# Four modulation pieces moved from the router to the last output projection pieces of layer 0

### Which function is being tuned?

```python
def adaln_params(cond, w, b):
    m = jax.nn.silu(cond) @ w + b
    return jnp.split(m[:, None, :], 6, axis=-1)

# per layer, for the prompt and for the sample
h = modulate(x, norm_mix_w[i], m[0], m[1])
x = x + m[2] * mixer(h)                      # even layer: concat(y_ssd, y_att) @ w_out
x = x + m[5] * hier_moe(modulate(x, norm_ffn_w[i], m[3], m[4]), ...)

def hier_moe(h, w_rg, b_rg, w_re, b_re, w_gate, w_up, w_down):
    g_logit = t @ w_rg + b_rg; g_sel = argmax(g_logit)
    e_logit = (t @ w_re + b_re) of the selected group; top 2 of 4
    hg = t @ w_gate; hu = t @ w_up
    return (silu(hg) * hu * combine) @ w_down
```

### Which lines change?

Four of the eight pieces leave the router. Pieces 32 to 35 now stand between the output projection pieces 5, 6 and 7 and among the tails; 36 to 39 stay in the router. The order of the loads changes with it, and the modulation of unit 4 is turned and written one output piece earlier.

```diff
-                  + [("o", c) for c in range(4, 8)] + [("a", i) for i in range(32, 40)]
+                  + [("o", 4), ("o", 5), ("a", 32), ("o", 6), ("a", 33), ("a", 34), ("o", 7)] + [("a", i) for i in range(35, 40)]
...
                 out(4)
+                ada_turn(4)
                 out(5)
-                ada_turn(4)
                 pe.wait_ge(S("part_added"), 4)
                 tail(0)
                 tail(1)
+                ada(32)
                 out(6)
                 tail(2)
                 tail(3)
+                ada(33)
+                ada(34)
                 out(7)
-                for k in range(4, KT):
+                for k in range(4, KT - 2):
                     tail(k)
+                ada(35)
+                tail(6)
+                tail(7)
...
-                fill(32, 33)
+                fill(36, 37)
                 pe.wait_ge(S("parts_copied"), 2 * l + 2)
...
                 mm(pe, ps[:, 4, 64:128], C(ONES), FOLDB, True, True).then_inc(S("logits"), 1)
-                fill(33, 34)
                 pe.wait_ge(S("rstd_tok"), l + 1)
...
                 last.then_inc(S("rstd_all"), 1)
-                fill(34, 36)
+                fill(37, 38)
                 for n, g in enumerate(TOK_ORDER):
...
                     last.then_inc(S("htok_raw"), 1)
-                    if n == 1:
-                        fill(36, 37)
-                fill(37, 38)
...
                 add_out(4)
+                ada_mods(4)
                 add_out(5)
-                ada_mods(4)
                 add_out(6)
```

### What did one profiled run look like?

How to read it: one execution, slowest core, us unless ns; L and a number is a source line. 1 busy time by engine, 2 the same in 40 slices (tenths; PEclk the granted TensorE clock), 3 DMA queues, 4 the chain that set the end, 5 groups by cost and what they waited for, 6 DMA issues and landing times.

```text
span 1072.2 us, 13056 instructions
## 1 busy us (share of the span) xinstructions
PE 999.7 (93%) x5370; PEld 640.2 (60%) x5370; DVE 277.5 (26%) x556; ACT 196.4 (18%) x394; POOL 49.4 (5%) x55
## 2 busy tenths in 40 slices
PE   6899999999999999999997999678998999999995
PEld 3677757767794444444433888468885444444433
DVE  2456542343415100000004000560525000000003
ACT  2224231422304100000004001501014100000003
POOL 0602120000010000000000000000010000000000
PEclk9899999999999999999999999865977999999997
DMA  9996456585769999999995443010066999999960
GB/s 367 334 329 224 153 210 236 182 327 204 287 271 399 387 425 423 425 424 424 424 406 174 147 157 118 0 40 1 1 274 262 393 425 424 425 425 424 424 285 40
DMA packets 81669, 302.89 MB, mean 282 GB/s; under 512 B 5262, under 2 KB 49048, under 8 KB 50904
## 3 DMA queue, kind: packets, MB, share of 16 engines
q1 hardware_dynamic: 73808, 295.91, 70.0%
q10 hardware_dynamic: 7047, 5.49, 1.6%
q0 software_dynamic: 768, 0.83, 0.4%
HBM read 298.81 MB, written 3.41 MB: 282 GB/s over the span
## 4 chain that ended last, share of the span: by engine, by line
PE 87%; DVE 6%; DMA 4%; ACT 2%; issue 1%; SPq 1%; DVEq 0%; ACTq 0%
PE ps L307 84%; PE ps L482 2%; DMA ring<-in_w_in_even_dram 2%; DMA conv<-in_w_ada_dram 2%; DVE hT L1543 0%; SPq L325 0%; DVE rstd L1502 0%; DVE conv L1804 0%; DVE hT L1508 0%; DVE tiny L1849 0%; DVE wide L1779 0%; DVE wide L1793 0%; DVE wide L1792 0%; DVE wide L1778 0%; DVE wide L1797 0%
## 5 line engine op out<-in xcount | busy, mean ns | idle before, releaser
L307 PE MATMUL ps<-ring,wide 128*64 128x512 f32 x768 | 171.0, 594 | 1.5 <-ACT wide L1408 1.5
L307 PE MATMUL ps<-hT,ring 128*128 128x256 f32 x576 | 127.7, 381 | 0.4 <-DMA ring<-in_w_in_even_dram 0.4
L307 PEld LDWEIGHTS ps<-hT,ring 128*128 128x128 f32 x576 | 108.5, 190 | 19.8 <-issue 4.2
L307 PEld LDWEIGHTS ps<-ring,wide 128*64 128x64 f32 x768 | 53.7, 137 | 107.1 <-issue 105.1
L307 PE MATMUL ps<-conv,wide 128*64 128x512 f32 x384 | 112.6, 593 | 0.8 <-DVE wide L1885 0.8
L307 PE MATMUL ps<-wide 128*128 (+4 forms) x512 | 85.8, 336 | 2.9 <-DVE wide L1922 1.6
L307 PEld LDWEIGHTS ps<-wide 128*128 128x128 f32 (+1 forms) x512 | 73.1, 188 | 12.2 <-DVE wide L1922 3.4
L307 PEld LDWEIGHTS ps<-conv,wide 128*64 128x64 f32 x384 | 35.8, 137 | 73.8 <-issue 71.9
L1930 DVE TENSOR_TENSOR wide<-wide,ps 128x512 f32<-128x512 f32 x16 | 16.8, 1053 | 203.3 <-PE ps L307 203.3
L307 PEld LDWEIGHTS ps<-wide,xtok 128*128 128x128 f32 x512 | 60.6, 198 | 13.4 <-issue 9.7
L307 PE MATMUL ps<-wide,xtok 128*128 (+1 forms) x512 | 63.6, 284 | 2.3 <-ACT wide L1413 1.5
(11 more groups left out here) (279 smaller groups left out, 1010.8 us busy)
## 6 DMA issues: line engine op xcount, KB each, us to landing
ring<-in_w_down_exp_dram SPq DMA_DIRECT2D x64, 1024.0 KB, 11.7
conv<-in_w_gate_exp_dram SPq DMA_DIRECT2D x48, 1024.0 KB, 12.3
ring<-in_w_ada_dram SPq DMA_DIRECT2D x44, 1024.0 KB, 8.1
ring<-in_w_up_exp_dram SPq DMA_DIRECT2D x32, 1024.0 KB, 17.2
qT<-in_w_gate_exp_dram SPq DMA_DIRECT2D x16, 1024.0 KB, 14.9
zs<-in_w_up_exp_dram SPq DMA_DIRECT2D x16, 1024.0 KB, 14.7
yatt<-in_w_up_exp_dram SPq DMA_DIRECT2D x16, 1024.0 KB, 16.4
ring<-in_w_in_even_dram SPq DMA_DIRECT2D x14, 1024.0 KB, 7.4
```

Of the source, the lines that this page charges most:

```text
L307: return pe.matmul(out, lhsT, rhs, start=first, stop=last, skip_group_check=shared)
```

### How long did it take before?

| what | value |
|---|---|
| median of 3 runs | 1076.61 us (1074.87 to 1076.8) |
| profiled execution | 1074.47 us, span 1072.2 us, granted TensorE clock 0.946 of full |
| TensorE busy | 999.7 us (93%) |
| VectorE busy | 277.5 us (26%) |
| ScalarE busy | 196.4 us (18%) |
| DMA | 302.89 MB, mean 282 GB/s |
| chain that ended last, by engine | PE 87%, DVE 6%, DMA 4%, ACT 2% |

### Did it help?

The kernel needs nearly the same time, 0.44% more.

The changed kernel takes 1080.09 us (median of 8 runs, 1077.74 to 1080.34) against 1075.27 us before (8 runs, 1070.99 to 1076.8). The ratio is 1.0044, with a 95% interval of 1.0028 to 1.0059. The profiled execution took 1080.31 us with a span of 1078.0 us, 5.8 us more than the span of before.

The account below looks back on a forecast made before the run. The prediction took the kernel around the change to be bound by TensorE, then VectorE. Its terms, +4.1 - 0.85 us, gave 1079.8 us; with a 35% risk of a clock drop (1083 us) it forecast 1080.5 us, range 1078.2 to 1084.5.

Parts of the forecast that it names:

- The pieces lengthen a stretch that has no gap: Projection stretch of layer 0: four added pieces, about 1.0 us each, lengthen it by all of their 4.1 us.
- Only the piece ahead of the broadcast was on the path: Layer 0 router: removing the piece at 324.95 lets the broadcast of the reciprocals start earlier, giving back 0.85 us.
- The other pieces leave idle time behind: Layer 0 router: VectorE's small steps from 326.75 to the selection at 333.9 do not depend on them; nothing gained.
- The new order of the loads costs nothing: Last output weight, issued behind five expert loads near 293 us, lands near 307, needed near 315: no cost.
- Earlier loads of the experts buy nothing: MoE after the router: TensorE pairs run back to back with no wait for a load, so no gain.
- The clock: Layer 0 router: with fewer fillers TensorE's clock might drop, about 3 us more, 1083 us; chance 35%.
- The net work term: Projection stretch and router together: +4.1 us for the pieces less 0.85 us given back, about +3.2 us.
- the sum of 1079.8: Whole kernel: predicted time from +4.1 - 0.85 us, before the risk of a clock drop.
- The way to a faster kernel that I named: Layer 0 router: fillers also delay token transposes and copies, so it gives back all 4.1 us and a little: 1075.8 us.

### Why was the prediction right and where it was wrong?

The main cause of the measured outcome: about 3.5 us of matmuls were moved from waits, where they had cost 0.84 us in all, into a stretch in which TensorE has no wait, so that only the 0.84 us came back; on top of that the waits in the router, now empty, let TensorE's clock fall to half, for 1.6 to 3.3 us more. With the moved pieces cut to one small matmul each, which leaves out a part of layer 1's modulation, the stretch they had been put in was 37.74 us, as in the kernel before, instead of 41.26, and the kernel took 1074.9 us where the changed one took 1078.9 on the same chip. With dummy matmuls put into the emptied waits the clock stayed at 1.00, and the end of the router, from the rank matmuls (which count each token's place at its expert) to the first pair of experts, took 6.98 us as in the kernel before, instead of 10.29 and 8.59 in the two profiles of the changed kernel. The whole kernel then took 1076.5 us, with more work in it than the changed one.

Point by point:

- The pieces lengthen a stretch that has no gap. This held, since TensorE is busy 27.00 of 27 us there after the change as it was 23.00 of 23 before. The size was off: I took 4.1 us for four pieces, from rows of 1.06 us for one and 1.92 us for two. These rows show that the second piece adds only 0.86: a row's length holds the end of its last matmuls, which overlaps with what follows. In the traces four pieces add 3.52 us, 0.88 each.
- Only the piece ahead of the broadcast was on the path, and taking it away gives back 0.85 us. This held: 0.84 us in the changed kernel, and the same with that piece alone moved in the kernel before.
- The other pieces leave idle time behind and VectorE's small steps keep their pace. This held: 7.24 us from the normalization to the ranks in both.
- The new order of the loads costs nothing. This held: with the order kept and the pieces cut, the stretch is as long as before to the hundredth. In the changed kernel the last output weight was issued at 292.70 us and landed 16.0 us later, and its piece began at 314.24.
- Earlier loads of the experts buy nothing. This held: from the first pair of experts to the end it is 731.23 us before and 731.27 after.
- The clock. I gave a drop of the layer 0 router a chance of 35% and 3 us, so the likeliest case was the one without it. That step failed: in three profiles without the fillers (two of the changed kernel, one with the pieces cut) the clock fell each time, and in three profiles with fillers (before, with dummy matmuls, with one piece moved) it never did. The stretch from the rank matmuls to the first pair took 10.29, 8.59 and 8.56 us against 6.98, 6.98 and 6.98. The price I gave, 3 us, was near the larger of the two that came, 3.31, but in two of three profiles it was 1.6. My ground for it was weaker than I took it. I read the 0.50 in layer 1's router as the work of its missing fillers, but there the clock had fallen ahead of the router, in the statistics. A slice of the kernel before, in which TensorE was busy all of the time (slice, length, busy time of PE, PEld, DVE, ACT and POOL, PEclk, DMA share, GB/s):

```profile
790.00:800.00 10.00, 10.00 (x52) 9.10 (x51) 0.31 (x1) 0.72 (x3) 0.97 (x2) 0.50 1.01 426
```

So that router shows what the low clock costs, and not what brings it; that emptied waits bring it in layer 0 is shown by the dummy matmuls.

The forecast of 1080.5 us lies close to the measured 1080.09 in part by luck. It started from 1076.61 us, the median of three runs of the kernel before; over eight runs that is 1075.27, 1.34 less. From its start it forecast 3.9 us more, and 4.8 were measured. The net work term was 0.57 too large (3.25 us for 2.68), and the clock was given only the 0.7 us between the sum of 1079.8 and the forecast. The high start and the large work term made up for the clock term that I had left mostly out. The work terms alone, 3.52 - 0.84 = 2.68 us over 1075.27, give 1078.0; the other 2.1 us of the median fit the clock drop of 1.6 to 3.3. With the changed kernel measured again, 1078.9 us against 1075.5, only 0.7 us are left for the drop, less than any trace shows. So the two costs are shown by the stretches of the traces; how the medians divide is not, since the clock in the router of layer 1 varies by as much.

The way to a faster kernel that I named, that the pieces had been delaying more of the router than one wait, is ruled out by the kernel before with only the piece ahead of the broadcast moved behind it: there the wait became 0.84 us shorter, and behind the broadcast nothing in the router did (7.23 us to the ranks and 6.98 from there, against 7.24 and 6.98).

### What carries over to other kernels?

Work that fills waits is free only where it ends before the awaited result; find the one piece that does not, and move that one alone. Moving just it behind the broadcast gave 1072.6 us against 1075.5, of which the traces put 0.84 us down to the move, where moving four of them ahead of the router gave 1078.9. And before fillers are taken out of a stretch with waits, allow for a fall of the clock in the sum: here emptying the waits cost 1.6 to 3.3 us where 0.84 was saved, and matmuls whose result nobody reads were worth their place. A stretch elsewhere that runs at a low clock tells its price; what brought it there has to be read from the slices ahead of it.

### What did the runs show of the hardware?

I had not expected the price of the drop to differ so much for the same code. In one execution of the changed kernel the rank matmuls already ran at half clock, 2.31 us, and in the other they ran at full clock, 1.29 us, and the drop came in the piece after them; the router stretch differed by 1.7 us. The Trainium skill, page "TensorE: Matmul & The Clock Gate", section "What's actually happening", says that the monitor behind the gate runs on its own and does not start over with the kernel, so that the point of a switch varies. These two executions fit that; that it is the reason is not shown.

The moment of recovery varies as well. In layer 1 the rank matmuls took 2.32 us in the kernel before and 1.29 in the one with one piece moved, with the same code around them, and the router from there to its first pair of experts 10.04 and 8.43 us. That is 1.6 us of a whole run, nearly twice what the piece itself saves, so a change of 0.1% in this kernel cannot be read from the total and must be read from its stretch.
